# First norm's sums of squares moved to the scalar engine, first weight groups prepared between the feature steps, in a four-layer fp32 block on one core

### Which function is being tuned?

```python
def rms_norm(x, g):
    xf = x.astype(F32)
    y = xf * lax.rsqrt(jnp.mean(xf * xf, axis=-1, keepdims=True) + EPS)
    return (y * g).astype(x.dtype)

def modulate(h, shift, scale):
    return h * (1.0 + scale[:, None, :]) + shift[:, None, :]

# in hybrid_layer
    mod = c_act @ w_ada + b_ada          # c_act = silu(c)
    shift1, scale1, gate1, shift2, scale2, gate2 = jnp.split(mod, 6, axis=-1)
    h = modulate(rms_norm(x, norm1_g), shift1, scale1)
    (rq, rk, rv, ...) = jnp.split(h @ w_in, split_points, axis=-1)
```

### What was edited?

ACT forms the sums of squares of both token tiles itself, with an ACTIVATE of `Square` and an accumulated output, as soon as `x` is there; the square root gets the factor 1/D. DVE no longer runs `bn_stats` for this norm. It takes the two reciprocals inside its row of modulation loads, after 6 and after 8 of them. Behind the 16 modulation loads it cuts group 0, then joins the modulation with the gains and runs the features. Between them it cuts group 1 (with modulation load 18) ahead of feature 3, group 2 ahead of feature 5 and group 3 (with modulation load 21) ahead of feature 7. ACT rounds groups 0 and 1 ahead of feature 0, group 2 ahead of feature 2, group 3 ahead of feature 4.

```diff
                     for t in range(TT):
-                        act.wait_ge(*V["spread", sec, t])
+                        if sec != "start":
+                            act.wait_ge(*V["spread", sec, t])
                         go(norm.std[t], norm.square[t] if sec not in LN_SITES else norm.mean_var[t][:, 1:2], ACT.Sqrt,
-                           "std", sec, t, bias=eps_of[sec])
+                           "std", sec, t, bias=eps_of[sec], scale=1.0 / D if sec == "start" else 1.0)
...
                     for k in range(KD):
+                        if sec == "start" and k in (0, 2, 4):
+                            round_weights(1 + k // 2)
                         act.wait_ge(*V["y32", sec, k])
...
             act.activation(c_row, c_row, ACT.Silu).then_inc(*S("c_act"))
+            act.wait_ge(s_x, 16)
+            for t in range(TT):
+                act.wait_ge(*S.newest())
+                act.activation(norm.y0[:, t, :], x_tok[:, t, :], ACT.Square, accum_out=norm.square[t]).then_inc(*S("square", t))
             act.wait_ge(*V["consts"])
             act.wait_ge(s_in, 32)
-            act.wait_ge(s_x, 16)
...
             def cut_weights(upto):
 
                 while cut[0] < len(loads) and group_of.get(cut[0], -1) <= upto:
-                    s = cut[0]
-                    if s in ada_of:
-                        modulate(s, *ada_of[s])
-                    else:
-                        n = group_of[s]
-                        dve.wait_ge(*HI[n])
-                        dve.tensor_tensor(cut_lo[slot_of[n]], raw[s % RAW_SLOTS][:, :, :],
-                                          cut_hi[slot_of[n]].bitcast(F32), ALU.subtract).then_inc(*LO(n))
-                    cut[0] += 1
+                    take_load()
+
+            def take_load():
+                s = cut[0]
+                if s in ada_of:
+                    modulate(s, *ada_of[s])
+                else:
+                    n = group_of[s]
+                    dve.wait_ge(*HI[n])
+                    dve.tensor_tensor(cut_lo[slot_of[n]], raw[s % RAW_SLOTS][:, :, :],
+                                      cut_hi[slot_of[n]].bitcast(F32), ALU.subtract).then_inc(*LO(n))
+                cut[0] += 1
...
                 for k in range(KD + 1):
+                    if sec == "start" and k in (3, 5, 7):
+                        cut_weights(k // 2)
                     if k < KD:
...
-            cut_weights(-1)
+            for t in range(TT):
+                for _ in range(6 - 4 * t):
+                    take_load()
+                root_of("start", t)
+            cut_weights(0)
             dve.wait_ge(s_in, 32)
-            dve.wait_ge(s_x, 16)
             modulated(0, 0, 16)
             for at in range(n_stages):
                 if at == 0:
-                    site("start", 0)
+                    features("start", pair_of["start"])
```

### Where does the old version spend its time?

One profiled execution on the slowest core, in us unless ns is written; L12 is line 12 of the kernel. 1 busy time (PEld: TensorE's weight loads), 2 busy tenths in 40 slices (PEclk: granted clock), 3 DMA queues, 4 the chain that ended last, 5 costly groups with the idle time before them and its releaser, 6 DMA issues.

```text
span 2334.7 us, 37283 instructions
## 1 busy us (share of the span) xinstructions
PE 2189.7 (94%) x15122; PEld 2014.1 (86%) x15122; DVE 1533.3 (66%) x2046; ACT 1151.7 (49%) x1514; POOL 11.0 (0%) x24
## 2 busy tenths in 40 slices
PE   1899999989899999999999899999999899989998
PEld 1788999987788999988997889977997798869986
DVE  6767687775767677765555786546554875567545
ACT  2545544553545555654443755435443754445443
POOL 0000000000000000000000000000000000000000
PEclk9999999999999999999999999999999999989998
DMA  7556755764556654555554356544554321126550
GB/s 276 216 190 220 241 197 182 232 225 139 202 190 220 236 194 164 193 189 193 184 166 151 121 180 237 186 139 177 194 189 145 119 91 55 55 91 230 187 189 31
DMA packets 109915, 409.30 MB, mean 175 GB/s; under 512 B 12305, under 2 KB 12305, under 8 KB 108209
## 3 DMA queue, kind: packets, MB, share of 16 engines
q1 hardware_dynamic: 107568, 392.22, 49.3%
q0 software_dynamic: 2176, 14.71, 1.7%
HBM read 405.83 MB, written 1.05 MB: 174 GB/s over the span
## 4 chain that ended last, share of the span: by engine, by line
PE 76%; DVE 14%; ACT 5%; issue 3%; DMA 1%; DVEq 0%; SPq 0%; ACTq 0%
PE psum L635 16%; PE psum L636 16%; PE psum L637 16%; PE psum L714 5%; PE psum L715 5%; PE psum L716 5%; DVE cut_lo L1876 2%; DVE work L1820 2%; ACT work L1285 2%; DVE work L1831 2%; DVE work L1827 1%; DMA raw<-in_stream 1%; PE psum L1079 1%; ACT cut_hi L1294 1%; DVE x_tok L1820 1%
## 5 line engine op out<-in xcount | busy, mean ns | idle before, releaser
L1876 DVE TENSOR_TENSOR cut_lo<-raw,cut_hi 128x1024 fp32r<-128x1024 f32 x649 | 780.0, 1223 | 473.1 <-ACT cut_hi L1294 472.1
L635 PE MATMUL psum<-h_hi,cut_hi 128*128 128x256 f32 x3328 | 958.9, 288 | 24.4 <-DVE cut_lo L1876 17.5
L636 PE MATMUL psum<-h_lo,cut_hi 128*128 128x256 f32 x3328 | 948.9, 285 | 0.0
L637 PE MATMUL psum<-h_hi,cut_lo 128*128 128x256 f32 x3328 | 947.8, 285 | 0.0
L1294 ACT ACTIVATE cut_hi<-raw 128x1024 fp32r<-128x1024 f32 x649 | 665.6, 1053 | 479.3 <-PE psum L637 250.8
L635 PEld LDWEIGHTS psum<-h_hi,cut_hi 128*128 128x128 f32 x3328 | 645.2, 194 | 34.4 <-issue 20.0
L636 PEld LDWEIGHTS psum<-h_lo,cut_hi 128*128 128x128 f32 x3328 | 645.1, 194 | 1.0 <-issue 1.0
L637 PEld LDWEIGHTS psum<-h_hi,cut_lo 128*128 128x128 f32 x3328 | 644.3, 194 | 0.0
L714 PE MATMUL psum<-cut_hi,g_hi 128*128 128x512 f32 x656 | 259.4, 395 | 4.6 <-DVE cut_lo L1876 3.0
L715 PE MATMUL psum<-cut_lo,g_hi 128*128 128x512 f32 x656 | 258.0, 393 | 0.0
L716 PE MATMUL psum<-cut_hi,g_lo 128*128 128x512 f32 x656 | 257.9, 393 | 0.0
(11 more groups left out here) (174 smaller groups left out, 1878.8 us busy)
## 6 DMA issues: line engine op xcount, KB each, us to landing
raw<-in_stream SPq DMA_DIRECT2D x745, 512.0 KB, 4.3
work<-in_ln_rows POOLq DMA_DIRECT2D x6, 1024.0 KB, 5.2
work<-in_tab POOLq DMA_DIRECT2D x2, 1664.0 KB, 7.2
work<-in_tabc POOLq DMA_DIRECT2D x1, 1088.0 KB, 6.5
x_tok<-in_x POOLq DMA_DIRECT2D x1, 1024.0 KB, 10.2
work<-in_taba POOLq DMA_DIRECT2D x1, 1024.0 KB, 5.0
out<-x_tok SPq DMA_DIRECT2D x1, 1024.0 KB, 3.9
work<-in_c_row SPq DMA_DIRECT2D x1, 512.0 KB, 3.9
```

Source lines behind the costliest of these rows:

```text
L635: pe.matmul(out, hi, pair[0][:, k, :], start=first, stop=False)
L636: pe.matmul(out, hi, pair[1][:, k, :], start=False, stop=False)
L637: third = pe.matmul(out, lo, pair[0][:, k, :], start=False, stop=last)
L1876: dve.tensor_tensor(cut_lo[slot_of[n]], raw[s % RAW_SLOTS][:, :, :], cut_hi[slot_of[n]].bitcast(F32), ALU.subtract).then_inc(*LO(n))
```

### How long did it take before?

| | |
|---|---|
| median of three runs | 2331.94 us (2325.91 to 2338.24) |
| the profiled execution, its own time | 2336.48 us |
| its span, first to last instruction | 2334.7 us |
| TensorE (PE) busy | 2189.7 us (94%) |
| DVE busy | 1533.3 us (66%) |
| ACT busy | 1151.7 us (49%) |
| mean granted TensorE clock | 0.974 of full |

### What happened to the run time?

The edit hardly moved the run time (-0.36%).

The changed kernel takes 2324.86 us (median of 16 runs, 2320.28 to 2330.08), the kernel before 2333.82 us beside it (16 runs). The ratio is 0.9964, with a 95% interval of 0.9954 to 0.9974: 8.4 us faster by the ratio, 9.0 us by the medians. All times in rows are us from the start of the span.

A forecast was written before the change was run, and what follows sets the result against it. PE, busy 94% of the span, was taken to bound the kernel, its end moving with ACT's copy of `small0`; that chain moves 68.60 - 59.0 = 9.6 us, so 2331.94 - 9.6 = 2322.3 us; 8 in 10 from 2313 to 2334.

The forecast's parts named there:

- the bounds of load 28: Start of layer 0: undisturbed, load 28 lands at 55.7 us, giving 12.9 us; 2 us later than forecast gives 7.6.
- The norm leaves no trace behind the modulation: First norm: Squares and roots hidden under DVE's modulation loads, the last of which ends at 32.9 us.
- The last `h_lo` at 49.7 us: End of the first features on DVE: 49.7 instead of 50.31 us, with four groups and two modulation loads already done.
- PE's lead: End of `rq0`, the first projection: PE 13.3 us ahead, 11 if its clock is low for the last 24 matmuls.
- Load 28 and the tables: Load 28, issued behind the tables, lands 7.6 us later at 59.0 us; group 8's rounding starts there instead of at 68.60.
- the far bound: Load 28 also waits for loads 26 and 27, landing 2 us later than forecast; the gain is then 7.6 us.
- The copy sets the end, PE's lead doesn't: ACT's copy of `small0` starts the chain to group 11: it moves 9.6 us; PE's wait there grows from 5.73 to about 9.4.
- The shift passes to the end: Everything after the chain is driven by semaphores, nothing by fixed time, so the 9.6 us pass to the end.
- Rival A: Load 28 shares with the tables, landing at 57.0 us: chain moves 11.6 us, time 2320.3 us; chance 0.17.
- Rival B: A step between 52 and 70 us or a later wait takes the lead: 0 to 4 us, about 2330; chance 0.13.
- Rival C: More low-clock stretches of PE, 1.6 us each; decides beyond six added, ten more give 2338 us; chance 0.10.

The follow-up runs named there:

- norm alone: The changed kernel with the groups cut behind the features again, so only the norm is moved; 2326.68 us, 0.9968 of the kernel before.
- groups alone: The kernel before with the groups rounded and cut between the features, the norm left on DVE; 2331.66 us, 0.9998 of the kernel before.
- copy first: The changed kernel with ACT copying `small0` before it rounds group 8, and DVE cutting group 8 one step later; 2320.67 us, 0.9940 of the kernel before.
- before, tables late: The kernel before with POOL issuing layer 0's tables only when group 8 has been rounded; 2340.55 us, 1.0026 of the kernel before.
- change, tables late: The changed kernel with POOL issuing both of layer 0's tables only when group 8 has been rounded; 2325.63 us, 0.9966 of the kernel before.
- small table first: The changed kernel with the small table issued at once on its own semaphore, the large one after group 8's rounding; 2319.88 us, 0.9938 of the kernel before.
- the copy's edit: ACT copies `small0` ahead of group 8's rounding: on the kernel before 2332.53 us, 0.9992; on the changed kernel 2320.67 us, 0.9940 of the kernel before.

### Why was the prediction right, point by point?

Forecast 2322.3 us, 9.6 us faster than before; measured 2324.86 us, 9.0 us faster by the medians, 8.4 by the ratio. The time lies in the range for 8 in 10 (2313 to 2334) and in the forecast's own one (2316 to 2328). Of the 2.6 us between forecast and measurement, 1.9 are the starting point: the prediction took the median of three runs, 2331.94 us, and sixteen give 2333.82. The forecast's own range also holds less than it says: 6 us of scatter alone make it, and with the bounds of load 28 it would be 2313 to 2330 us.

- **The norm leaves no trace behind the modulation.** Right. Square took 1.06 us, its read-out 0.18 us, and no table load stands between the Silu and the Squares; the root was ready at 16.7 us, 1.2 us before DVE wanted it. The last modulation load ended at 32.54 us (forecast 32.9): a reciprocal between two loads widened their spacing from 1.41 to 1.44 us (16.77 to 18.21 us), where 0.25 us had been summed for each.
- **The last `h_lo` at 49.7 us.** It came at 47.59 + 0.96 = 48.55 us, 1.15 us earlier. The term was mis-sized: 0.36 us of it is the modulation's earlier end, and the rest lies in the inserted steps, which I had given their full durations and gaps, while a cut starts before the recorded end of the step ahead (group 0's at 32.47 us, the modulation load ends at 32.54). Right was that four groups and two modulation loads are done by then.
- **PE's lead.** Forecast 13.3 us, measured 14.4; it follows from the point above. PE's matmuls came 0.21 us apart until 39.9 us, within the first two features, and 0.12 us from there on, close to the two spacings (0.22 and 0.12) that the prediction had taken from the kernel before; the clock column says 1.00 for both stretches, there as here.
- **Load 28 and the tables.** The mechanism held, the size didn't: 9.2 us from issue to landing instead of 7.6. Loads 26 and 27 were still on their way when the tables started; that is the far bound that the prediction named (up to 2 us later), and it decided. The runs agree with it: the load issued behind the tables (28, or 22 in the old order) took 7.6 us (before) and 7.2 (norm alone) where no other load was on its way, and 9.2 (the change), 9.8 (groups alone) and 10.0 us (copy first) where two were. Without the tables ahead the same load took 3.1 us (before, tables late) and 3.2 (change, tables late), so the two loads cost nothing by themselves. How they make the tables cost more is open; no run isolates it. The two misses, 1.15 us earlier and 1.6 us later, cancelled each other by luck: the rounding of group 8 started at 59.38 us, forecast 59.0.
- **The copy sets the end, PE's lead doesn't.** Shown by three runs: the groups alone give PE 6.8 us at its start and no time; the norm alone gives nearly all; moving only the copy, with load 28 as late as before, gives another 5.6 us by the ratios (4.2 at the stop and at the marker). PE's stop was 9.10 us, forecast 9.4, and ended at 84.94, forecast 84.6.
- **The shift passes to the end.** Right as far as the marker (9.23 us). Behind it single profiled executions differ by several us in their clock; only the medians say that the shift stays.
- **Rival A (load 28 shares with the tables)** fell: the load came later, not earlier. Between 51.2 and 54.7 us SP's queue moved 7 packets while POOL's moved 85; in the microsecond from 49.7, with loads 26 and 27 still landing, it had moved 53 beside POOL's 8. The Trainium skill ("DMA: Bandwidth & Descriptors", section "Queues, rings and completion order") has each DMA engine take turns between queues packet by packet, and gives a packet there as typically 9 to 17 descriptors. If each 13 KB piece that the profile counts is one descriptor, 85 of them are an estimated 5.3 for each of the 16 DMA engines, fewer than one such packet. So these 3.5 us don't contradict the page; they contradict the equal share that the prediction made of it.
- **Rival B (the lead is lost)** fell for the change as a whole; for the groups by themselves it is what happens, which only a run of that half shows.
- **Rival C (the clock)** didn't come in the change (0.976), but the run with both tables late shows its price at one place: 16 matmuls lost in 4 us.

Where the 5 us by which the small table first brings group 11 forward come from can be read off PE's waits between 52 and 95 us: 9.1, 1.0 and 0.5 us in the change, together 10.6, and the one stop of 6.2 us in the run with the small table first. That is 4.4 us less, with group 11 there 4.8 us earlier; the stop alone, from 9.10 to 6.19 us, shows only part of it, as the waits ahead of it are gone too.

### What carries over to other kernels?

When a change gives an engine a lead, look for the next place at which that engine stops, and predict what ends that stop, not the lead: here PE won 14.4 us at one point and the kernel 9. Where an engine works through a hand-written order, a small step that starts a long chain shouldn't stand behind one that waits for a transfer; the order costs nothing as long as something else is later, and becomes the bound as soon as the rest is made faster (the copy's edit: 0.08% on the old kernel, not told from nothing; 0.24% on the new one). A late large transfer can't be moved without asking what small one rides behind it.

### What did the runs show of the hardware?

- Two DMA queues with work at the same time weren't served alike throughout: with 13 KB pieces of the tables (1.13 MB in 85 packets) in one queue and 4 KB pieces in the other, the second moved 0.02 MB in the 3.5 us from 51.2 us. In the microsecond from 49.7 both had moved bytes (0.11 and 0.18 MB). A load's time from issue to landing went from 3.1 and 3.2 us without the tables to between 7.2 and 10.0 us with them.
- A transfer of 48 KB took 10.9 us to land behind one of 1664 KB on the same queue, and 3.6 us when it went ahead of it (the run with the small table first, issued at 48.71 us).
- A Square of 128x1024 with an accumulated sum costs 1.06 us and 0.18 us for the read-out on ACT, and needed no table load of its own behind a Silu.
